# Transposed probabilities in one PSUM bank, in two rounds, and merged rows transposed one unit later

### Which function is being tuned?

```python
def hybrid_layer(x, g_pre, g_post, w_in, w_conv, sinks, w_proj_conv, w_proj_attn, w_out):
    h = rmsnorm(x, g_pre)
    proj = jnp.einsum('btd,de->bte', h, w_in)
    xc, bg, cg, zc, q, k, v, za, ga, gb = jnp.split(proj, SPLIT_IDX, axis=-1)
    ua = jax.nn.silu(zc) * short_gated_conv(xc, bg, cg, w_conv)      # width-3 convolution
    ya = jnp.einsum('btc,cd->btd', ua, w_proj_conv)
    q = rope(q, positions); k = rope(k, positions)
    # in blocks of 128 queries, over the 128 keys before and the 128 own keys:
    #   logits = q k^T / 8, masked;  m = max(max(logits), sink);  p = exp(logits - m)
    #   probs = p / (sum(p) + exp(sink - m));  out = probs v
    yb = jnp.einsum('bta,ad->btd', jax.nn.silu(za) * sliding_window_attention(q, k, v, sinks), w_proj_attn)
    merged = jax.nn.sigmoid(ga) * ya + jax.nn.sigmoid(gb) * yb
    y = jnp.einsum('btd,de->bte', merged, w_out)
    return x + rmsnorm(y, g_post)
```

### What was edited?

The transposed probabilities get a bank of their own (`side_ps` 2, which the transposed queries use earlier and the merged rows later), and the scores keep banks 0 and 1. One bank holds half of a step's transposes, so these go in two rounds: the 128 keys before after unit s+6, the 128 own keys after s+7. ScalarE and VectorE split each round by itself at s+7 and s+8. The second round waits for the first round's low part, and the first round for the second one's of the step before; the waits between scores and transposes are gone. The transposes of the first half of the merged rows, and the high and low parts made from them, each come one unit later.

```diff
-        pt_flat, q_flat, o_flat = side_ps[:, 0:2, :].rearrange("p k n -> p (k n)"), side_ps[:, 2, :], side_ps[:, 3, :]
-        pt_ps = pt_flat.rearrange("p (s h n) -> p s h n", s=2, h=UNIT_HEADS)
-        q_ps = q_flat.rearrange("p (c n) -> p c n", n=P)
+        pt_flat, o_flat = side_ps[:, 2, :], side_ps[:, 3, :]
+        pt_ps = pt_flat.rearrange("p (h n) -> p h n", h=UNIT_HEADS)
+        q_ps = pt_flat.rearrange("p (c n) -> p c n", n=P)
...
             def scores(u):
...
                 if u > 0:
                     pe.wait_ge(scores_used, u)
-                if u > 1:
-                    pe.wait_ge(pt_lo_ready, u - 1)
...
-            def transpose_p(u):
+            def transpose_p(u, side):
                 pe.wait_ge(probs_ready, u + 1)
-                pe.wait_ge(scores_used, min(u + 2, STEPS))
-                if u > 0:
-                    pe.wait_ge(pt_lo_ready, u)
-                for side in range(2):
-                    for head in range(UNIT_HEADS):
-                        ins = nc.tensor.transpose(pt_ps[:, side, head, :], prob[:, u % 2, head, side * P:(side + 1) * P],
-                                                  ident[:, :])
+                if u == 0 and side == 0:
+                    pe.wait_ge(q_ready, 2 * TT)
+                if u > 0 or side > 0:
+                    pe.wait_ge(pt_lo_ready, 2 * u + side)
+                for head in range(UNIT_HEADS):
+                    ins = nc.tensor.transpose(pt_ps[:, head, :], prob[:, u % 2, head, side * P:(side + 1) * P],
+                                              ident[:, :])
                 ins.then_inc(pt_transposed, 1)
...
             def values(u):
-                pe.wait_ge(pt_lo_ready, u + 1)
+                pe.wait_ge(pt_lo_ready, 2 * u + 2)
...
             def attention(unit):
-                    if behind == 6:
-                        transpose_p(u)
+                    if behind in (6, 7):
+                        transpose_p(u, behind - 6)
...
             def transpose_merged(half, t):
                 if half == 0 and t == 0:
-                    pe.wait_ge(q_ready, 2 * TT)
+                    pe.wait_ge(pt_lo_ready, 2 * STEPS)
...
-                if unit in (YAB + 2 * SLABS, YAB + 2 * SLABS + 1):
-                    transpose_merged(0, unit - YAB - 2 * SLABS)
+                if unit in (YAB + 2 * SLABS + 1, YAB + 2 * SLABS + 2):
+                    transpose_merged(0, unit - YAB - 2 * SLABS - 1)
...
-            def probs_hi(u):
-                act.wait_ge(pt_transposed, u + 1)
+            def probs_hi(u, side):
+                act.wait_ge(pt_transposed, 2 * u + side + 1)
                 if u > 0:
                     act.wait_ge(o_ready, u)
-                copy(pt_hi_flat, pt_flat).then_inc(pt_hi_ready, 1)
+                copy(pt_hi_side[side], pt_flat).then_inc(pt_hi_ready, 1)
...
-                    if behind == 7:
-                        probs_hi(u)
+                    if behind in (7, 8):
+                        probs_hi(u, behind - 7)
...
-            def probs_lo(u):
-                dve.wait_ge(pt_hi_ready, u + 1)
-                minus(pt_lo_flat, pt_flat, f32(pt_hi_flat)).then_inc(pt_lo_ready, 1)
+            def probs_lo(u, side):
+                dve.wait_ge(pt_hi_ready, 2 * u + side + 1)
+                minus(pt_lo_side[side], pt_flat, f32(pt_hi_side[side])).then_inc(pt_lo_ready, 1)
```

More of the change, by code:

```diff
@@ L138, in build @@
         m_hi, m_lo = h_hi[:, :, 0:T], h_lo[:, :, 0:T]
-        pt_hi_flat, pt_lo_flat = (a[:, :, :, :].rearrange("p s h n -> p (s h n)") for a in (pt_hi, pt_lo))
+        pt_hi_side, pt_lo_side = ([a[:, side, :, :].rearrange("p h n -> p (h n)") for side in range(2)]
+                                  for a in (pt_hi, pt_lo))
         zeros = qu[:, 0:2, :]
@@ L278, in _ @@
                 load_pair(pair)
-            sp.wait_ge(pt_transposed, STEPS)
+            sp.wait_ge(pt_transposed, 2 * STEPS)
             sp.dma_start(gpost, g_post.broadcast_to([P, D])).then_inc(gpost_loaded, 16)
@@ L716, in _ @@
                     conv_hi(now - GATES - 2)
-                if now in (YAB + 2 * SLABS + 1, YAB + 2 * SLABS + 2):
-                    merged_hi(0, now - YAB - 2 * SLABS - 1)
+                if now in (YAB + 2 * SLABS + 2, YAB + 2 * SLABS + 3):
+                    merged_hi(0, now - YAB - 2 * SLABS - 2)
             for half in range(2):
@@ L814, in scale_scores @@
                 if u >= 2:
-                    dve.wait_ge(pt_transposed, u - 1)
+                    dve.wait_ge(pt_transposed, 2 * (u - 1))
                 nc.vector.memset(carrier[:, :], 0.0)
@@ L953, in _ @@
                 for u in range(STEPS):
-                    if now - scores_after(u) == 7:
-                        probs_lo(u)
+                    behind = now - scores_after(u)
+                    if behind in (7, 8):
+                        probs_lo(u, behind - 7)
                 if now in (Y + 2, Y + 3):
@@ L985, in _ @@
                     merge((last - YAB) // SLABS)
-                if now in (YAB + 2 * SLABS + 1, YAB + 2 * SLABS + 2):
-                    merged_lo(0, now - YAB - 2 * SLABS - 1)
+                if now in (YAB + 2 * SLABS + 2, YAB + 2 * SLABS + 3):
+                    merged_lo(0, now - YAB - 2 * SLABS - 2)
             dve.wait_ge(gpost_loaded, 16)
```

### What did one profiled run look like?

The page is one execution under the profiler, slowest core; times in us unless marked ns, Lnnn a source line. Parts: engine busy times, 40 slices in busy tenths (PEclk is TensorE's granted clock), DMA queues, the critical chain, the costliest instruction groups (busy, mean ns, idle before and its releaser), DMA issues.

```text
span 316.2 us, 4710 instructions; the slowest of 8 cores (313.9 to 316.2 us)
## 1 busy us (share of the span) xinstructions
PE 296.6 (94%) x1845; PEld 267.3 (85%) x1845; DVE 214.3 (68%) x367; ACT 173.9 (55%) x299; POOL 4.4 (1%) x18
## 2 busy tenths in 40 slices
PE   6689999989799999999999999999999998999992
PEld 4589888989798999999998999888888886888881
DVE  1657888995858686868677659995444467566615
ACT  3626555457567666575766776794454334344320
POOL 1100000000000000000000000000000000000001
PEclk9859999999999999999999999999999999999998
DMA  6972885364433343434444435675656465464003
GB/s 160 348 253 74 284 230 156 120 220 168 140 133 135 133 136 133 136 133 135 135 145 149 143 111 177 209 248 176 239 143 237 159 219 175 135 191 141 0 2 133
DMA packets 8661, 51.31 MB, mean 162 GB/s; under 512 B 1344, under 2 KB 1600, under 8 KB 3008
## 3 DMA queue, kind: packets, MB, share of 16 engines
q1 hardware_dynamic: 8640, 51.02, 49.9%
HBM read 49.96 MB, written 1.05 MB: 161 GB/s over the span
## 4 chain that ended last, share of the span: by engine, by line
PE 76%; DVE 12%; ACT 4%; issue 4%; DMA 3%; SPq 1%; DVEq 0%; POOLq 0%; POOL 0%; ACTq 0%
PE ring_ps L318 29%; PE ring_ps L308 28%; PE side_ps L318 7%; DVE w_lo L730 4%; PE side_ps L412 3%; DMA x_rows<-x 3%; PE side_ps L426 2%; PE side_ps L401 2%; PE ring_ps L369 1%; PE ring_ps L363 1%; DVE att L727 1%; ACT w_hi L528 1%; DVE qu L730 1%; PE side_ps L350 1%; DVE prob L820 1%
## 5 line engine op out<-in xcount | busy, mean ns | idle before, releaser
L730 DVE TENSOR_TENSOR w_lo<-w_raw,w_hi 128x1024 fp32r<-128x1024 f32 x90 | 109.6, 1222 | 62.9 <-ACT w_hi L528 62.7
L528 ACT ACTIVATE w_hi<-w_raw 128x1024 fp32r<-128x1024 f32 x90 | 93.8, 1055 | 51.9 <-PE ring_ps L318 42.2
L308 PE MATMUL ring_ps<-h_hi,w_lo 128*128 128x256 f32 (+1 forms) x320 | 91.2, 285 | 0.0
L308 PE MATMUL ring_ps<-h_lo,w_hi 128*128 128x256 f32 (+1 forms) x320 | 90.4, 282 | 0.0
L308 PE MATMUL ring_ps<-h_hi,w_hi 128*128 128x256 f32 (+1 forms) x320 | 90.4, 282 | 0.0
L308 PEld LDWEIGHTS ring_ps<-h_lo,w_hi 128*128 128x128 f32 x320 | 60.8, 190 | 0.3
L308 PEld LDWEIGHTS ring_ps<-h_hi,w_lo 128*128 128x128 f32 x320 | 60.8, 190 | 0.3
L308 PEld LDWEIGHTS ring_ps<-h_hi,w_hi 128*128 128x128 f32 x320 | 60.8, 190 | 0.0
L318 PE MATMUL ring_ps<-w_hi,h_lo 128*128 128x512 f32 x96 | 37.5, 391 | 0.0
L318 PE MATMUL ring_ps<-w_lo,h_hi 128*128 128x512 f32 x96 | 37.4, 389 | 0.0
L318 PE MATMUL ring_ps<-w_hi,h_hi 128*128 128x512 f32 x96 | 37.4, 389 | 0.0
(11 more groups left out here) (111 smaller groups left out, 381.1 us busy)
## 6 DMA issues: line engine op xcount, KB each, us to landing
w_raw<-weights SPq DMA_DIRECT2D x44, 1024.0 KB, 5.3
w_raw<-weights SPq DMA_DIRECT2D x2, 512.0 KB, 8.2
x_rows<-x SPq DMA_DIRECT2D x2, 512.0 KB, 9.1
out<-zc SPq DMA_DIRECT2D x4, 256.0 KB, 2.3
zc<-x SPq DMA_DIRECT2D x1, 512.0 KB, 3.4
prob<-g_post SPq DMA_DIRECT2D x1, 512.0 KB, 7.2
mask<-masks SPq DMA_DIRECT2D x1, 384.0 KB, 10.6
rope<-tables SPq DMA_DIRECT2D x1, 192.0 KB, 10.7
```

What stands on the lines that cost most here:

```text
L308: ins = nc.tensor.matmul(dst, w[:, kt, :], moving[:, kt, cols], start=kt == 0 and n == 0, stop=kt == KT - 1 and n == 2)
L528: return nc.scalar.activation(dst, src, ACT.Copy)
L730: return nc.vector.tensor_tensor(dst, a, b, ALU.subtract)
```

### How long did it take before?

| | |
|---|---|
| time, median of 3 runs | 318.16 us (317.11 to 318.75) |
| the profiled execution's own time | 318.0 us |
| its span, slowest core (all cores) | 316.2 us (313.9 to 316.2) |
| busy: PE, DVE, ACT | 296.6 us (94%), 214.3 us (68%), 173.9 us (55%) |
| granted TensorE clock, by core | 0.980 to 0.993 |
| chain that ended last, by engine | PE 76%, DVE 12%, ACT 4%, issue 4%, DMA 3% |

### What did the forecast say?

TensorE was taken to bound attention and merge. Returns of 4.0 us in attention and 1.7 in the merge, less 0.6 for switches and 0.3 in the first unit, gave 4.8 us less: 313.4 us, range 311.2 to 316.0.

### Did it help?

Faster: a run takes 0.57% less time than it did.

| | before | after |
|---|---|---|
| time, median | 318.19 us (6 runs) | 316.14 us (6 runs) |
| ratio | | 0.9943, 95% interval 0.9916 to 0.9969 |
| profiled execution: its own time, span of its slowest core | 318.0 us, 316.2 us | 316.32 us, 314.5 us |
| spans of all cores | 313.9 to 316.2 us | 312.0 to 314.5 us |

The kernel is 0.6% faster, 2.0 us by the medians. One of the six runs before was slow (347.73 us); the ratio and its interval leave it out and compare the means of the others (317.9 and 316.1 us). Two parts of the page after: busy times (us, share of the span, instructions) and the chain that ended last, by engine.

The account below looks back on a forecast made before the run.

Parts of the forecast that it names:

- The merge: Merged rows' transposes, one unit later: TensorE's 1.5 us wait for the gates tile and a refill go, returning 1.7 us.
- The chain's period: Attention steps: halving ACT's copy and DVE's subtraction shortens their loop by about 1.0 us, from 15.0 to 14.0 us.
- The refill behind each wait: Attention: refilling TensorE's pipe costs about 0.15 us per stall; with 3.1 us from six stalls, 4.0 us in all.
- Eight more switches to a group of transposes: Attention: eight extra switches to a transpose group cost perhaps 0.6 us, given as an estimate.
- The wait in the first step: First attention unit: TensorE waits 1.9 us for the first low half in place of 1.6, losing 0.3 us.
- The last step: Last attention unit: no wait or loss claimed; only the first unit was said to keep its stall.
- The clock: Whole kernel: the clock does not change; no time was assigned to it.
- The rival named in the forecast: Attention: second round waits for its bank every unit, 0.9 instead of 0.5 us; total 317.5 us; no separate chance given.

### Why was the prediction wrong?

The measured cause first. The kernel became 2.0 us faster (316.14 us, ratio 0.9943) because the merged rows are transposed one unit later: alone that gives 316.59 us, while the new bank and the two rounds alone give 318.35 us, no change. In attention TensorE lost its six waits of 0.5 us ahead of the transposes (steps 1 to 6). But ACT and DVE, which had caused them, became only 0.42 us per step faster, and new waits in the first and the last step took that gain back.

- **The merge, 1.7 us.** Forecast: the wait for the gates tile (1.5 us) and one refill. Measured from matmul to matmul: 1.76 us. Right.
- **The chain's period, forecast 14.0 us.** This is the first of two steps that failed. The forecast saw rightly that ACT and DVE run a closed chain from step to step (the split of the transposed probabilities into high and low parts, the next weights, denominators and normalisation, weights and convolution, the next step's scores and exponentials, and the split again), 15.0 us long, but said that halving the copy and the subtraction takes 1.0 us out of it, so that TensorE, at 14.3 us, would be the slower one. The chain became 0.42 us shorter, 14.55 us. As soon as the subtraction was short, the chain ran over another branch: ACT's copy, its copy of a convolution result and its rounding of the next weights, which the long subtraction had covered before; DVE waits 0.53 us for those weights. TensorE's own pace is 14.23 us (the forecast had 14.3, right), measured when 0.50 us of convolution work was left out of each step of the kernel after too. So six steps return 6 x 0.42 = 2.5 us and not the 4.0 us, less 0.6 for the switches, of the forecast. Proof that the chain paces the steps: leaving out 0.50 us of VectorE's convolution work in each step of the kernel before brought the steps from 14.97 to 14.47 us and all six waits to 0.05 us or less, with the shared banks untouched, and the kernel from 317.75 to 313.4 us. That the parallel branch is what stopped the shortening is read from the timeline; no run shortened that branch alone.
- **The refill behind each wait, forecast 0.15 us.** The forecast had no row for it. The runs show 0.2 us: a wait of 0.53 us goes with a step 14.97 - 14.23 = 0.74 us above TensorE's own pace, and one of 0.12 us with a step 14.55 - 14.23 = 0.32 us above it.
- **Eight more switches to a group of transposes, forecast 0.6 us.** This term too rested on no row, and they cost nothing. From the last matmul ahead of a group to the third behind it, a group of four takes 0.80 us (82.22 to 83.02 in the kernel after) and a group of eight without a wait 1.23 us (187.15 to 188.38 in the kernel before). Less the 0.36 us of three matmuls that is 2 x 0.44 against 0.87 us.
- **The wait in the first step, forecast 1.9 in place of 1.6 us.** Measured 2.0 us. Right, about 0.4 us lost.
- **The last step, absent from the forecast.** This is the second step that failed. Before, step 7 had no wait. Now its second round waits 1.7 us for the first round's low part, which VectorE takes behind the attention gate. It loses 1.8 us with the refill. With the low part placed ahead of the gate, that wait is 0.3 us, the stage 1.3 us shorter and the kernel takes 315.05 us. The forecast had counted seven waits of TensorE and checked only the first for what the second round waits for. This is the largest part that it missed.
- **The clock, forecast unchanged.** That missed as well, at a small price. On three of the eight cores TensorE's granted clock fell from 1.00 to 0.50 (2.4 to 1.2 GHz) for some 3.4 us behind the first wait. It cost those cores 0.4 us of the attention stage.

The sum for attention: 2.5 - 0.4 - 1.8 = 0.3 us, where 0.2 to 0.3 us was measured on the cores at full clock and about nothing on the other three; the forecast had 4.0 - 0.6 - 0.3 = 3.1. With the merge: forecast 4.8 us, measured 2.0. The forecast's "faster by over 0.5%" came out, by luck: the merge alone gives it (ratio 0.9951), and the attention part, from which two thirds of the gain were to come, gives none (1.0007).

The rival named in the forecast, a wait of the second round in every step because the chain does not get shorter, was nearer in kind: on the cores at full clock that wait is there, 0.12 us long, and every step is held 14.55 - 14.23 = 0.32 us by the chain. Its price was not: it gave the wait 0.9 us, and took 0.6 us for switches from the gain.

That a wait inside the steps is not worth its length was shown directly: with the first round of step 0 split one unit earlier, its 2.0 us wait was gone, step 1 waited 1.8 us, and the attention stage gained 0.5 us. The Trainium skill (Perfetto Trace Analysis, Optimization Strategy) reads the same gap repeating on the engine that should be saturated as a possible sign of too little SBUF or PSUM. Here the measurements decide against that reading: with a bank of their own for the transposes, taken in two rounds, the time changed by a ratio of 1.0007, and 0.50 us less of VectorE's work per step removed the gaps with no bank added. The same section's other advice, to find how the dependencies can start sooner or complete faster, is what the runs bear out.

### What carries over to other kernels?

When a gap of the bound engine repeats with a fixed period, first look whether the engines that release it have a chain that closes on itself with that period. If so, the gap is worth at most the difference between the two paces, and only work taken off the chain, not off the wait, moves it. When work is cut from one branch of such a chain, time the parallel branch too, and check each new wait in the last pass by itself: nothing behind it absorbs it.

### What did the hardware show that was not expected?

A wait of TensorE of 2.0 us was followed by half the granted clock on three cores and not on the other five, in one and the same execution. The windows of the slowest core after the change (us, busy and instructions of PE, PEld, DVE, ACT, POOL, then clock, DMA share, GB/s):

```profile
83.00:88.00 5.00, 3.00 (x26) 2.82 (x25) 3.37 (x11) 3.72 (x12) 0.00 (x0) 1.00 0.67 210
88.00:93.00 5.00, 5.00 (x32) 5.00 (x31) 2.64 (x5) 3.51 (x8) 0.00 (x0) 0.66 0.43 120
93.00:98.00 5.00, 5.00 (x41) 4.83 (x40) 4.89 (x13) 2.28 (x3) 0.00 (x0) 1.00 0.24 90
```

TensorE was idle 2.0 us of the first window; in the second it is busy all the time and yet executes 32 matmuls where the third has 41. They start 0.213 us apart instead of 0.120, which over 15 of them (88.98 to 92.18 us) is 1.4 us. The stage of these cores is only 0.4 us longer than that of the others (122.1 against 121.7 us): the five cores at full clock could not use their lead, since the chain held them at 14.55 us per step, while the three caught up at 14.23 to 14.26. ACT's normalisations show it on both kinds: 14.55 us apart on core 0, and on the slow-clock cores too, but for one interval of 14.96 to 15.00 us behind the slow stretch, and that is the 0.4 us. With that wait taken away in step 0, the drop came on one core of eight, behind the new 1.8 us wait of step 1. In the kernel before, with 1.6 us as its longest wait there, it came on none. In two other executions with the same 2.0 us wait it came on five cores (the attention part alone) and on four (the wait of the last step shortened). Which core falls and which does not was not settled. The Trainium skill (Perfetto Trace Analysis, Matmul Optimizations) asks for matmuls back to back in batches, as the engine scales its power with its use. The windows of the three slow-clock cores agree; the other five had the same 2.0 us wait and show no drop.
